# Waits and orders at stage borders, sinks by VectorE and a shorter first soft chain in a three-block transformer kernel

**Profile.** How to read it: one execution, slowest core, us unless ns; L and a number is a source line. 1 busy time by engine, 2 the same in 40 slices (tenths; PEclk the granted TensorE clock), 3 DMA queues, 4 the chain that set the end, 5 groups by cost and what they waited for, 6 DMA issues and landing times.

```text
span 1152.4 us, 23523 instructions
## 1 busy us (share of the span) xinstructions
PE 1112.3 (97%) x9201; PEld 1064.2 (92%) x9201; DVE 724.7 (63%) x1015; ACT 574.1 (50%) x823; POOL 453.1 (39%) x436
## 2 busy tenths in 40 slices
PE   6999999999999999999999999998998989999998
PEld 6897699999999879999999989998998979999998
DVE  5776747777555847777736655366746667776543
ACT  4546745555444564555534447643446445444433
POOL 4464714666302651666612112203533023666400
PEclk9999999999999999999999999998999999999999
DMA  9730147666555325666655553333334445666552
GB/s 291 227 122 26 39 131 206 186 187 190 179 183 165 111 75 147 183 183 186 186 192 166 161 170 110 112 110 103 119 110 132 162 110 147 182 182 182 183 180 77
DMA packets 226407, 175.39 MB, mean 152 GB/s; under 512 B 8720, under 2 KB 207632, under 8 KB 226208
## 3 DMA queue, kind: packets, MB, share of 16 engines
q1 hardware_dynamic: 225056, 173.00, 50.4%
q10 hardware_dynamic: 1248, 1.35, 0.3%
q0 software_dynamic: 32, 0.03, 0.0%
HBM read 173.32 MB, written 1.05 MB: 151 GB/s over the span
## 4 chain that ended last, share of the span: by engine, by line
PE 80%; DVE 8%; ACT 6%; issue 3%; POOL 3%; DMA 0%; DVEq 0%; SPq 0%; ACTq 0%; POOLq 0%
PE psum L626 24%; PE psum L620 24%; PE psum L621 23%; DVE w_l L1701 2%; ACT work L1405 2%; ACT w_h L1269 2%; PE psum L1127 1%; PE psum L654 1%; POOL work L2564 1%; DVE work L1896 1%; PE psum L648 1%; POOL work L2566 1%; PE psum L744 1%; PE psum L1206 0%; PE psum L771 0%
## 5 line engine op out<-in xcount | busy, mean ns | idle before, releaser
L620 PE MATMUL psum<-xh,w_h 128*128 128x256 f32 (+2 forms) x1792 | 448.3, 287 | 10.3 <-ACT w_h L1326 7.7
L621 PE MATMUL psum<-xl,w_h 128*128 128x256 f32 (+2 forms) x1792 | 442.4, 284 | 0.0
L620 PEld LDWEIGHTS psum<-xh,w_h 128*128 128x128 f32 x1792 | 339.2, 189 | 14.3 <-ACT w_h L1326 7.7
L621 PEld LDWEIGHTS psum<-xl,w_h 128*128 128x128 f32 x1792 | 340.1, 190 | 0.6
L1701 DVE TENSOR_TENSOR w_l<-raw,w_h 128x2048 fp32r<-128x2048 f32 (+2 forms) x91 | 203.1, 2232 | 149.4 <-ACT w_h L1269 149.2
L1269 ACT ACTIVATE w_h<-raw 128x2048 fp32r<-128x2048 f32 x92 | 167.6, 1822 | 210.3 <-PE psum L626 198.6
L626 PE MATMUL psum<-xh,w_l 128*128 128x256 f32 (+2 forms) x1792 | 251.6, 283 | 1.3 <-DVE w_l L1701 1.3
L626 PEld LDWEIGHTS psum<-xh,w_l 128*128 128x128 f32 x1792 | 230.5, 189 | 1.9 <-DVE w_l L1701 1.7
L2460 POOL TENSOR_TENSOR work<-work 128x256 f32<-128x256 f32 x66 | 162.8, 2467 | 139.8 <-ACT work L1452 139.8
L2033 DVE TENSOR_TENSOR w_l<-raw,w_h 128x2048 fp32r<-128x2048 f32 x66 | 151.4, 2293 | 14.3 <-ACT w_h L1448 14.0
L620 PE MATMUL psum<-hid_h,w_h 128*128 128x256 f32 (+1 forms) x592 | 148.7, 282 | 1.1 <-DVE work L2324 0.8
(11 more groups left out here) (311 smaller groups left out, 1411.3 us busy)
## 6 DMA issues: line engine op xcount, KB each, us to landing
raw<-in_ffn_w_gu SPq DMA_DIRECT2D x88, 512.0 KB, 4.7
raw<-in_w_in SPq DMA_DIRECT2D x26, 1024.0 KB, 5.2
raw<-in_ffn_w_down SPq DMA_DIRECT2D x40, 512.0 KB, 4.7
raw<-in_w_ffn_up SPq DMA_DIRECT2D x22, 512.0 KB, 4.0
raw<-in_w_ffn_gate SPq DMA_DIRECT2D x22, 512.0 KB, 5.2
raw<-in_w_ffn_down SPq DMA_DIRECT2D x20, 512.0 KB, 4.7
raw<-in_nsa_w_in SPq DMA_DIRECT2D x9, 1024.0 KB, 5.4
raw<-in_swa_w_qkv SPq DMA_DIRECT2D x5, 1024.0 KB, 5.6
```

The lines of the kernel that those rows point to most:

```text
L620: mm(dst, parts[0][:, k, cols], high, start=first, stop=False)
L621: mm(dst, parts[0][:, k, cols], low, start=False, stop=False)
```

**Old kernel.**

| what | us |
|---|---|
| median of 3 runs | 1154.58 (1153.19 to 1154.68) |
| profiled execution | 1154.24, span 1152.4 |
| PE busy | 1112.3 (97%) |
| PEld busy | 1064.2 (92%) |
| DVE busy | 724.7 (63%) |
| ACT busy | 574.1 (50%) |
| POOL busy | 453.1 (39%) |

**Task.**

```python
# SWA: the sink joins the softmax
m = jnp.maximum(jnp.max(s, axis=-1, keepdims=True), sink)
p = jnp.exp(s - m)
p = p / (jnp.sum(p, axis=-1, keepdims=True) + jnp.exp(sink - m))
# NSA: keys and values are compressed
blk = (t[:, :, cidx] + pe).reshape(b, g, n_cmp, CMP_LEN * hd)
return jax.nn.gelu(blk @ w1) @ w2
# feed-forward, behind a norm whose factor comes from a sum of squares
a, u = jnp.split(h @ w_gu, 2, axis=-1)
return (jax.nn.silu(causal_depthwise_conv(a, conv_w, conv_b)) * u) @ w_down
# third block: stick-breaking
u = jnp.where(strict, jax.nn.log_sigmoid(-z), 0.0)
w = jnp.where(strict, jnp.exp(jax.nn.log_sigmoid(z) + lax.cumsum(u, axis=3, reverse=True) - u), 0.0)
# third block: gated linear attention, o is then normed by head and scaled by silu(r)
decay = jnp.exp(jnp.where(causal, cum[:, :, :, None, :] - cum[:, :, None, :, :], -jnp.inf))
att = jnp.einsum('bhtd,bhsd,bhtsd->bhts', qi, ki, decay)
```

**Modification.** Orders and waits move at many places; apart from the sinks and one product of the linear attention, the work of each engine stays the same. The sinks are written into the score banks by VectorE (a copy) instead of added by TensorE (a product with a row of ones). The product of keys and decay for the first level of the linear attention goes from GpSimd to VectorE (`first_keys`); the last two value copies of ScalarE come behind the first decay. The waits of TensorE in front of the attention, the feed-forwards, the stick-breaking scores and the levels move to the instruction that needs them; the last two terms of a square sum run behind the first up chunk in the first two feed-forwards; low terms in the second half of each down projection lag one chunk. Loads of the compression weights and some small operations of ScalarE and VectorE go to later places, and two weight splits near the gated output change places with the root and the copies.

```diff
@@ order of loads
-                    if n in (2, 4):
-                        load_cmp(n // 4)
+                    if n in (3, 5):
+                        load_cmp((n - 3) // 2)
@@ TensorE: NSA attention
                 if ci >= 2:
                     pe.wait_ge(at_out, ci - 1)
+                else:
+                    pe.wait_ge(vt_taken, 3)
...
-            pe.wait_ge(vt_taken, 3)
             for i in range(1, 8 + 2):
@@ TensorE: SWA scores
-                for a in range(2):
-                    mm(S[a][:, 128:SW:258], ones[0:1, 0:128], nsinks[0:1, 2 * ci + a:2 * ci + a + 1].broadcast_to([1, 2]),
-                       start=False, stop=True, skip_group_check=True)
@@ TensorE: out_proj and ffn
-                if norm is not None:
+                if norm == 6:
                     sum_squares(norm, T, 6, 8, t0)
...
-                pe.wait_ge(proj_taken, n0)
+                if l == 2:
+                    pe.wait_ge(proj_taken, n0)
...
-                        pe.wait_ge(proj_taken, n + q - 3)
+                        pe.wait_ge(proj_taken, bank_free(n + q) if first else n + q - 3)
...
+                        if stream is not None and q == 0 and l < 2:
+                            sum_squares(norm - 1, T, 6, 8)
...
-                        for c in range(4):
+                        ahead = 1 if part == 0 and g else 0
+                        for x in range(4 + ahead):
+                            c = x
...
+                            c = x - ahead
+                            if c < 0:
+                                continue
                             if c == 0:
                                 pe.wait_ge(w_lo, parts[2] + 1)
@@ TensorE: stick-breaking
-            pe.wait_ge(proj_taken, N_IN2 + 12)
-            for tb in range(3):
-                turn(...)
-            pe.wait_ge(vt_taken, 4 + 3)
-            pe.wait_ge(kpad_ready, 1)
...
             def z_score(c):
+                if c == 0:
+                    pe.wait_ge(kpad_ready, 1)
+                if c == 1:
+                    pe.wait_ge(vt_taken, 4 + 3)
...
+                if i == 0:
+                    pe.wait_ge(proj_taken, N_IN2 + 12)
+                    for tb in range(3):
+                        w = min(128, T2 - 128 * tb)
+                        turn([(bank[SV_BANK[tb]][0:w, 128 * c:128 * c + 128], big2[:, 8 + c, 128 * tb:128 * tb + w])
+                              for c in range(4)], vt_done)
@@ TensorE: levels of the linear attention
-                    pe.wait_ge(vt_taken, 7 + 6)
...
+                    if lv == 1:
+                        pe.wait_ge(g_k_first, 1)
...
+                    if lv < 2:
+                        pe.wait_ge(vt_taken, 7 + 5 + lv)
@@ ScalarE: squares
-                    if c % 2 and i in STREAMS and i > 0:
+                    moved = c % 2 and i in STREAMS and i > 0
+                    if moved and c < 7:
                         line.put(fn(xh[:, c, t0:T], src[:, c, t0:T], ACT.Copy, scale=vec("g", 8 * i + c)), xh_odd)
                     line.put(fn(sq[:, c % 4, t0:T], src[:, c, t0:T], ACT.Square), sq_ready)
+                    if moved and c == 7:
+                        line.put(fn(xh[:, c, t0:T], src[:, c, t0:T], ACT.Copy, scale=vec("g", 8 * i + c)), xh_odd)
@@ ScalarE: linear attention
+            gla_values(0, 2)
+            high(M_IN2 + 18)
+            fn(scrap[:, :], eps_col[:, 0:1], ACT.Exp)
+            gla_values(2, 4)
             for lv in range(1, TOP + 1):
...
                 line.put(fn(d, d, ACT.Exp, scale=-1.0 / 16), g_decay)
+                if lv == 1:
+                    gla_values(4, 6)
@@ ScalarE: gated output
-            high(M_IN2 + 28)
             act.wait_ge(go_ss, 8)
             line.put(fn(go_rs[:, LEAD:T2], bank[6][:, LEAD:T2], ACT.Sqrt, ...), go_root)
+            high(M_IN2 + 28)
...
-            go_highs(0, 6)
+            go_highs(0, 4)
             high(M_GLO)
-            go_highs(6, 8)
+            go_highs(4, 8)
@@ VectorE: SWA scores
                 dve.wait_ge(at_scores, V_SWA + i + 1)
+                line.put(V.tensor_copy(banks(S, 2, SW)[:, :, 128:SW:258], each(nsinks[:, 2 * i:2 * i + 2], 2, axis=2)))
+                line.settle()
@@ VectorE: linear attention
+            def first_keys():
+
+                dve.wait_ge(g_decay, 1)
+                dst, k, d = (v.rearrange("p (q h) -> p q h", h=2)[:, :, 0]
+                             for v in (g_k[:, 1, :], big2[:, 16:20, :].rearrange("p n t -> p (n t)"), g_d[:, 1, :]))
+                line.put(V.tensor_tensor(dst, k, d, ALU.mult), g_k_first)
...
                     low(M_IN2 + 18 + lv)
+                if lv == 0:
+                    first_keys()
                 select(lv)
@@ GpSimd: linear attention
                     line.put(G.tensor_tensor(split(g_q[:, lv % 2, :], n)[:, :, 1, :], split(q, n)[:, :, 1, :],
-                                             split(d, n)[:, :, 1, :], ALU.mult))
+                                             split(d, n)[:, :, 1, :], ALU.mult), g_qk if lv == 1 else None)
+                    if lv == 1:
+                        continue
```

More of the change, by code:

```diff
@@ L317, in build @@
         at_pt_act = sem("at_pt_act")
-        at_high, sinks_ready = sem("at_high"), sem("sinks_ready")
+        at_high = sem("at_high")
         c1_ready, conv_mid, conv_ready, act_ready, hid_full, hid_high, hidden_ready = map(sem, (
@@ L325, in build @@
         g_log, g_x, g_abs, g_ln, g_cum = map(sem, ("g_log", "g_x", "g_abs", "g_ln", "g_cum"))
-        g_dist, g_decay, g_qk, g_att, g_sel = map(sem, ("g_dist", "g_decay", "g_qk", "g_att", "g_sel"))
+        g_dist, g_decay, g_qk, g_k_first, g_att, g_sel = map(sem, ("g_dist", "g_decay", "g_qk", "g_k_first", "g_att", "g_sel"))
         go_done, go_taken, go_sq, go_ss, go_root, go_inverse, go_spread, go_ready = map(sem, (
@@ L514, in bank_of @@
                 return (n - N_SWA) % 4
+            if N_NSA_O <= n < N_NSA_O + 8:
+                return (n - N_NSA_O) % 4
             if N_IN2 <= n < N_IN2 + 12:
@@ L533, in build @@
         PAIR = {c: c // 2 for c in range(28)} | {28: 14} | {c: 15 + (c - 29) // 2 for c in range(29, 53)}
+        SV_BANK = (6, 7, 2)
         def down_bank(c):
@@ L846, in _ @@
                 chunk(parts, 0 if n == 12 else n % 2 if n < 12 else (n - 13) % 2, KC, 48 if n == 12 else 128, T1)
-                if n == 3:
+                if n == 5:
                     pe.wait_ge(meta_sqsum, 1)
@@ L915, in pair_scores @@
                 pe.wait_ge(roped, NSA_ROPED + ci + 2)
-                if ci == 0:
-                    pe.wait_ge(sinks_ready, 1)
                 for a in range(2):
                     mm(S[a][:, 0:SW], ident_b[:, :], mask_b[:, :], start=True, stop=False, skip_group_check=True)
-                for a in range(2):
-                    mm(S[a][:, 128:SW:258], ones[0:1, 0:128], nsinks[0:1, 2 * ci + a:2 * ci + a + 1].broadcast_to([1, 2]),
-                       start=False, stop=True, skip_group_check=True)
                 for qb in range(2):
@@ L1003, in ffn, with up @@
                 assert line["n"] == n0, (line["n"], n0)
-                pe.wait_ge(proj_taken, n0)
-                def up(b, m, n, q0, stream=None):
+                if l == 2:
+                    pe.wait_ge(proj_taken, n0)
+                def up(b, m, n, q0, first=False, stream=None):
                     pe.wait_ge(w_hi, m + 1)
@@ L1021, in up @@
                                   xh[:, :, a:t1], True).then_inc(proj_done, 1)
-                up(m0 % 2, m0, n0, 0, STREAMS[norm - 1])
+                        if stream is not None and q == 0 and l < 2:
+                            sum_squares(norm - 1, T, 6, 8)
+                up(m0 % 2, m0, n0, 0, True, STREAMS[norm - 1])
                 if l == 2:
                     pe.wait_ge(h_tok_ready, 4)
-                up((m0 + 1) % 2, m0 + 1, n0 + 2, 2)
+                up((m0 + 1) % 2, m0 + 1, n0 + 2, 2, True)
                 with pe.Fori(0, (FC - 2) // 2) as i:
@@ L1035, in ffn @@
                         pe.wait_ge(hidden_ready, FC * l + k1)
-                        for c in range(4):
[L1037 to L1043, removed]
+                        ahead = 1 if part == 0 and g else 0
+                        for x in range(4 + ahead):
+                            c = x
+                            if c < 4:
+                                if part == 0 and (g == 0 or c == 3):
+                                    pe.wait_ge(proj_taken, line["n"] + c - 3)
+                                if part == 0 and g and c == 3 and l == 2:
+                                    pe.wait_ge(sq_ready, SQ_AT[8] + 4)
+                                dst, cols = bank[down_bank(44 + 4 * g + c)][:, 0:T], slice(128 * c, 128 * c + 128)
+                                for k in range(k0, k1):
+                                    high_terms(dst, parts, k - k0, cols, hh[:, k, :], hl[:, k, :], k == 0)
+                            c = x - ahead
+                            if c < 0:
```

(50 more changed lines are left out.)

**Effect.** The edit saved 1.8% of the run time.

The changed kernel takes 1133.24 us (median of 4 runs, 1132.49 to 1134.21) against 1154.57 us (4 runs) before: a ratio of 0.9819, 95% interval 0.9806 to 0.9832, or 21.3 us less. The forecast was 1143 us with a range of 1137 to 1149.

The account below looks back on a forecast made before the run. The prediction took TensorE, busy for 1112.3 of 1152.4 us, to bound the kernel. Its terms for removed work, closed idle and regained clock summed to 13.5 us, of which it took 11.5: 1143 us, range 1137 to 1149.

Parts of the forecast that it names:

- Sinks: 32 TensorE passes adding sinks to scores, 4.8 us, go to VectorE; part of the gain becomes waits; 3 us counted.
- Linear attention, waits: Level 1's 3.2 us wait for GpSimd's second product shrinks, as VectorE makes that product; 2.5 us counted.
- Clock: Behind the idle near 785 us, clock 0.66 then 0.83 over two 10 us stretches; 5 us lost, 2.5 us counted.
- Start, borders and gated output: Low terms' 3.0 us wait for low weights, 1.5 us counted; square sums, earlier weights and earlier slab, another 1.5 us.
- Stick and spread: Stick's first score no longer waits 1.4 us for value copies, 1 us; spread's 2.0 us reciprocal wait falls, 1.5 us.
- The 2 us taken off: Of the 13.5 us summed over all terms, only 11.5 us taken, as waits tend to reappear one step later.
- The way to a slower time: Moved waits open a TensorE gap with another 10 us low-clock stretch, sinks' copy stretches pairs: about 1160 us; slower 0.06.

**Why the prediction was right in direction and too small.**

The main cause of the 21.3 us is that TensorE, busy for 97% of the span, lost idle time in every stage but one, and with a wait of 3.2 us in the linear attention the low clock behind it. In the profiled executions idle time fell by 10.2 us. Busy time fell by 11.6 us: 3.9 us in the linear attention and 1.7 us in the first projections, the two stages that had a low clock before, 4.1 us with the 32 sink passes, and 1.9 us elsewhere. No single part carries it: with one part put back at a time the kernel took 1138.18 us (linear attention), 1139.65 us (start), 1137.68 us (stage borders), 1137.03 us (sinks) and 1139.46 us (the stick's opening and the gated output), against 1133.24 us with all of them.

The forecast was 11.5 us, of which 13.5 us were counted and 2 us taken off. Step by step:

- Sinks: it counted 3 us, as part of 4.8 us would turn into waits. The mechanism held: the wait for the scaled probabilities rose from 1.2 to 3.1 us and fell to 1.2 us with the passes put back. But 4.8 us is the time of these passes alone, and they overlap their neighbours in the records: with the passes put back, the second attention and the stage behind it were busy only 4.1 us more and idle 1.9 us less, a loss of 2.2 us.
- Linear attention, waits: it counted 2.5 us of a 3.2 us wait ahead of level 1. VectorE's product took 2.12 us and TensorE waits 1.7 us for it, so 1.5 us closed; 0.8 us in front of level 0 closed as well and 0.4 us opened in front of level 2, neither of which it had counted. In all the stage's idle time fell by 1.9 us.
- Clock: it took 5 us as lost behind the wait near 785 us and counted half. This is the first term that failed: in the two stages that had a low clock TensorE was busy 5.6 us less. With the linear attention put back, the 3.2 us wait and 10 us of low clock returned and the stage took 118.2 us, against 112.5 us; 3.8 us of the difference were busy time. With nothing changed but 17 passes in that wait, the clock stayed at full behind it and the kernel before took 1151.05 instead of 1153.95 us. The stretch of half clock near 77 us, 1.7 us of lost time, stood in the profile and was left out of the sum; why it is missing in the changed kernel's trace is not shown, and such stretches come at other places in the traces of the other kernels, so that part of the gain may be luck of this execution.
- Start, borders and gated output: it counted 1.5 us for the low weights and 1.5 us for square sums, earlier weights and the earlier slab together, 3 us. This is the second term that failed. The waits for the low weights fell by 1.9 us and those for squares by 1.4 us (5.0 to 3.6 us), and the waits of 1.1 us for a high part of the weights at the start and of 1.3 us in the gated output went, 5.7 us in all. These rows were at hand and not added up.
- Stick and spread: it counted 1 and 1.5 us. The stick's opening gave 2.6 us, as a 0.5 us wait for VectorE went with the 1.4 us and some busy time too, and the way to the spread 1.8 us.
- The 2 us taken off because waits reappear one step later: this failed too. Of the waits that reappeared, the 1.9 us behind the sinks were already allowed for in the sinks' term, and 0.7 of the 1.7 us for VectorE's product in the term of level 1; beyond that the linear attention's idle time fell short of its term by only 0.6 us. The 1.3 us that GpSimd's wait in the first attention grew by took the place of a wait whose closing the forecast hadn't counted.
- Not in the forecast at all: the 1.9 us of busy time in stages with full clock. With the stage borders put back 1.1 us of it came back, with the stick's opening 0.6 us.

The way to a slower time that it named, a new gap with another low stretch while the old one stays, did not come about. A weaker form is real: with the start or the sinks put back, the clock fell to 0.66 in the linear attention behind a wait of 1.7 us, where the changed kernel's profile shows full clock behind the same wait. The profiled execution of the changed kernel is a good one in this respect: its clock is below full only in the last 4 us, where TensorE has nothing left to do. Of its four runs, granted 0.995 to 0.998, the two below 0.998 probably have a low stretch as well. From the mean over all listed runs, 0.993 before and 0.997 after, the clock that came back in a usual execution is an estimated 4 us rather than the 6.8 us of the profiled pair (both with what falls into idle time). Not all of such time reaches the total: of the 20 listed runs of the kernel before, the six granted 0.991 or 0.992 took 1.8 us more on average than the eight granted 0.994 or 0.995, for some 3.3 us more of missing clock (an estimate from these means).

What stays open is what decides on the short low stretches of some 3.4 us that these executions show at different places (near 74, 97, 401, 758, 766 and 779 us), most of them in stretches where TensorE is hardly idle. No experiment here set them apart.

**What to carry to other kernels.**

When one engine is busy for 97% of the span, its idle time is the budget: add up every row of its waits that the change touches, at the size of the row less the wait that takes its place, and take nothing off a second time. For passes that go away, look at the busy time of their stage and not at their own time alone, as passes overlap. Read the granted clock by stretch as well, and price a low stretch behind an idle wait with the wait where the runs show them together, as here for the wait of 3.2 us; behind 1.7 us the clock was full in one kernel and low in two. When parts are put back one by one, compare the stage that each part touches, not the totals alone, and split it into idle and busy time, because a low stretch that moves to another stage can add 2 us to a total.

**What the runs showed of the hardware.**

A wait of 3.2 us on TensorE was followed by some 10 us at 0.50 of the granted clock, the 1.2 GHz level, in both executions that have it unfilled; the 16 passes behind it took 3.68 us, against 1.97 to 2.00 us at full. With 2.94 us of the wait filled with passes whose result nobody reads, the clock stayed at the 2.4 GHz level there. The Trainium skill, "TensorE: Matmul & The Clock Gate", section "Part 1: The HAM clock gate", says that the array's clock is set by how busy the engine has been recently, at half or full rate. This case's traces agree: 0.50 behind the idle wait and 1.00 with it filled.

More surprising was that the same 1.7 us wait, in the same order of work, was followed by full clock in one kernel (16 passes in 1.97 us) and by a low one in another (3.16 us), where only the start of the program, 700 us earlier, differed. A low stretch can also cost nothing, as in one execution: 1.7 us of missing clock shortly ahead of a wait of 1.7 us shrank the wait to 0.5 us and left the stage at 112.3 us, against 112.5 us without it.

VectorE's copy of the sinks into PSUM took a median of 161 ns for 128x4 elements, 8 times, some 1.3 us in all; on TensorE the same work had taken 32 passes with 4.8 us of their own time, 4.1 us of busy time without the overlap with their neighbours.
